# Two weight buffers laid out without unused columns between their rows

**Profiler page.** The page is one execution under the profiler, slowest core; times in us unless marked ns, Lnnn a source line. Parts: engine busy times, 40 slices in busy tenths (PEclk is TensorE's granted clock), DMA queues, the critical chain, the costliest instruction groups (busy, mean ns, idle before and its releaser), DMA issues.

```text
span 1468.1 us, 25592 instructions
## 1 busy us (share of the span) xinstructions
PE 1432.1 (98%) x10700; PEld 1417.0 (97%) x10700; DVE 880.0 (60%) x1128; ACT 640.4 (44%) x825; POOL 29.3 (2%) x62
## 2 busy tenths in 40 slices
PE   7999999999999999999999999999999999999996
PEld 7999999999999989999989999999999999999996
DVE  4555567586655775554575555576775557655544
ACT  4444345344334564443464444453523345544433
POOL 1000000000000000000000000000000000000000
PEclk9999999999999999999999999999999999999998
DMA  7444445544544544444444444445454544444451
GB/s 249 171 171 171 158 160 174 183 172 163 199 156 168 183 151 156 170 171 158 158 158 172 171 171 158 158 158 173 153 207 148 186 146 142 172 171 154 166 174 54
DMA packets 39564, 243.60 MB, mean 166 GB/s; under 512 B 4528, under 2 KB 4544, under 8 KB 15808
## 3 DMA queue, kind: packets, MB, share of 16 engines
q1 hardware_dynamic: 32976, 219.30, 43.0%
q0 software_dynamic: 5936, 22.01, 4.3%
q10 hardware_dynamic: 576, 1.18, 0.2%
HBM read 238.97 MB, written 3.50 MB: 165 GB/s over the span
## 4 chain that ended last, share of the span: by engine, by line
PE 92%; DVE 5%; ACT 1%; issue 1%; DMA 1%; SPq 0%; DVEq 0%
PE ps L373 27%; PE ps L372 27%; PE ps L371 27%; PE ps L552 2%; PE ps L543 2%; PE ps L410 1%; PE ps L415 1%; PE ps L411 1%; DVE wlo L878 1%; DVE y L1027 1%; DVE y L1035 1%; DMA raw<-in_ffn_wu 1%; PE ps L558 1%; DVE xl L1043 1%; ACT whi L651 1%
## 5 line engine op out<-in xcount | busy, mean ns | idle before, releaser
L878 DVE TENSOR_TENSOR wlo<-raw,whi 128x1024 fp32r<-128x1024 f32 x448 | 511.0, 1147 | 371.0 <-ACT whi L651 370.8
L651 ACT CAST whi<-raw 128x1024 fp32r<-128x1024 f32 x448 | 440.2, 985 | 571.6 <-PE ps L373 499.2
L373 PE MATMUL ps<-xh,wlo 128*128 128x288 f32 x1984 | 588.3, 297 | 0.0
L372 PE MATMUL ps<-xl,whi 128*128 128x288 f32 x1984 | 587.7, 296 | 0.0
L371 PE MATMUL ps<-xh,whi 128*128 128x288 f32 x1984 | 587.0, 296 | 0.1
L371 PEld LDWEIGHTS ps<-xh,whi 128*128 128x128 f32 x1984 | 376.2, 190 | 1.2 <-issue 0.3
L373 PEld LDWEIGHTS ps<-xh,wlo 128*128 128x128 f32 x1984 | 374.7, 189 | 0.0
L372 PEld LDWEIGHTS ps<-xl,whi 128*128 128x128 f32 x1984 | 373.9, 188 | 0.7
L371 PE MATMUL ps<-hh,whi 128*128 128x288 f32 (+1 forms) x1088 | 321.3, 295 | 0.0
L373 PE MATMUL ps<-hh,wlo 128*128 128x288 f32 (+1 forms) x1088 | 320.9, 295 | 0.0
L372 PE MATMUL ps<-hl,whi 128*128 128x288 f32 (+1 forms) x1088 | 320.3, 294 | 0.0
(11 more groups left out here) (169 smaller groups left out, 886.7 us busy)
## 6 DMA issues: line engine op xcount, KB each, us to landing
raw<-in_w_in SPq DMA_DIRECT2D x48, 1024.0 KB, 4.9
raw<-in_ffn_wu SPq DMA_DIRECT2D x44, 1024.0 KB, 4.9
raw<-in_ffn_wg SPq DMA_DIRECT2D x43, 1024.0 KB, 4.9
raw<-in_ffn_wd SPq DMA_DIRECT2D x32, 1024.0 KB, 4.9
raw<-in_ffn_wd SPq DMA_DIRECT2D x16, 768.0 KB, 4.2
pool<-in_cache_k POOLq DMA_DIRECT2D x16, 512.0 KB, 4.6
pool<-in_cache_v POOLq DMA_DIRECT2D x16, 512.0 KB, 4.6
raw<-in_w_o SPq DMA_DIRECT2D x8, 1024.0 KB, 5.0
```

The costliest lines, as they stand in the source:

```text
L372: mm(out, wh, ml, start=False, stop=False)
L373: return mm(out, wl, mh, start=False, stop=stop)
L651: s_.copy(whi[:, s, k0:k1, :], raw[:, s, k0:k1, :]).then_inc(hi_ready, 1)
L878: return v.tensor_tensor(out, full, high.bitcast(F32), sub)
```

**Timings so far.**

| | us |
|---|---|
| Time, median of 3 runs | 1468.76 |
| Lowest and highest run | 1467.04, 1469.94 |
| Time of the profiled execution | 1469.94 |
| Its span | 1468.1 |
| TensorE matmuls busy, 10700 of them | 1432.1 (98%) |
| TensorE weight loads busy | 1417.0 (97%) |
| VectorE busy | 880.0 (60%) |
| ScalarE busy | 640.4 (44%) |
| DMA hardware queue 1, share of 16 DMA engines | 43.0% |

**Computes.**

```python
def _swiglu(x, wg, wu, wd):
    return (jax.nn.silu(x @ wg) * (x @ wu)) @ wd

def _layer(x, k_mem, v_mem, conv_buf, lru_buf, h0, W):
    ...
    x = _layernorm(DN_ALPHA * x + 0.5 * _swiglu(x, ffn1_wg, ffn1_wu, ffn1_wd), ln1_g, ln1_b)
    m, new_conv, new_lru_buf, h_last = _mixer(...)   # z = x @ w_in; short conv, RG-LRU and
                                                     # memory attention branches; merged @ w_o
    x = _layernorm(DN_ALPHA * x + m, ln2_g, ln2_b)
    x = _layernorm(DN_ALPHA * x + 0.5 * _swiglu(x, ffn2_wg, ffn2_wu, ffn2_wd), ln3_g, ln3_b)
    return x, new_conv, new_lru_buf, h_last
```

**Change tried.** The two buffers are allocated with rows of 256 instead of 288. Their elements, the order of all instructions and the number of bytes moved stay as they are. The written and read patterns of a half block change from 4 rows of 256 with a step of 288 to 1024 consecutive elements; the start of a 128x128 weight tile in a partition moves from a multiple of 1152 bytes (plus 512 for the second) to a multiple of 1024 (plus 512). Each buffer becomes 2048 bytes shorter in each partition, so all tiles allocated behind both lie 4096 bytes lower.

```diff
@@ -126,9 +126,8 @@
         raw = sb("raw", [P, 2, 8, BC])
-
-        whi = sb("whi", [P, 2, 8, T], F32R)[:, :, :, 0:BC]
-        wlo = sb("wlo", [P, 2, 8, T], F32R)[:, :, :, 0:BC]
+        whi = sb("whi", [P, 2, 8, BC], F32R)
+        wlo = sb("wlo", [P, 2, 8, BC], F32R)
         x = sb("x", [P, KD, T])
```

**Predicted.** TensorE was taken to set the pace, hardly ever waiting for the weight split. With no change from the split or the weight reads, the sum was 1468.8 + 0 = 1469 us; predicted 1468.8 us, between 1463 and 1474.

**Effect.** Run time went up by 0.59%.

With rows of 256 the kernel took 1476.64 us (median of 5 runs, 1473.49 to 1478.96), against 1467.31 us (5 runs, 1466.07 to 1469.94) for the kernel before in the same comparison: a ratio of 1.0059, 95% interval 1.0048 to 1.0072. (The ratios are estimated from all the runs; the quotient of two medians can differ in the third decimal.) It is slower by 0.6%, and outside the predicted range. The execution profiled after took 1473.8 us.

The account below looks back on a forecast made before the run.

Parts of the forecast that it names:

- the weight reads: TensorE's reading of weight tiles: only the address changes, so 132 ns a matmul again, adding 0 us.
- The way to the other side: TensorE's matmuls: new addresses collide more with other engines' accesses, 1 ns each, 10.7 us, giving 1479.5 us; slower 0.12.
- The steps that held: Weight split: gaps cost nothing visible, VectorE 1224 ns and ScalarE 1046 ns again; under 1 of 14.1 us waits could return.

**Why the prediction was wrong.**

It said that nothing would change, 1468.8 us, and the kernel took 1476.64 us, against 1467.31 before.

**The main cause.** With rows of 288 in both the weight buffers and the activations, a weight tile and the moving tile multiplied with it always start at the same place within a 256-byte stretch of a partition, and so in the same half of it. Then a stream of matmuls can run at 131.67 ns from one to the next, and a long stage either does from its start to its end or runs at 132.78 ns throughout: 4422 matmuls in one trace of the kernel before and 4866 in another did, in different stages. With weight rows of 256 against moving rows of 288 the halves agree only for every second row, and every long stage runs at 132.78 ns. 1.11 ns x 4422 to 4866 is 4.9 to 5.4 us. The proof is by two edits in opposite directions: the kernel before with nothing but the tiles behind its weight buffers, the moving tiles among them, 128 bytes higher took 1476.42 us with no fast stage, and the kernel after with moving rows of 320, which puts all tiles into the same half, took 1464.51 us with every long stage fast. Streams of matmuls with no other engine at work show the same two times.

**What is left of the difference.** The two medians lie 9.3 us apart. The 5 runs of the kernel before in that comparison were low by chance, as far as can be told: 28 more executions averaged 1470.0 us (1466.5 to 1474.1), and 14 of the changed kernel 1476.4. Of these 6.4 us the pace gives about 5, if the untraced executions were like the two traced ones, and the granted clock (0.9909 before, 0.9902 after on average, at 1.5 us for each 0.001, as the changed kernel's own executions show) about 1. All set to a clock of 0.990 at that rate, the averages are 1476.7 us for the changed kernel, 1471.4 for the kernel before and 1467.7 for the changed kernel with moving rows of 320: 5.3 and 9.0 us below the first, where the counts of fast matmuls in the traces (4422 to 4866, and 8110, at 1.11 ns) give 4.9 to 5.4 and 9.0. Whether the pace has to do with the clock's part stays open.

**The step that failed: the weight reads.** The prediction said that "a tile is 128 consecutive elements of a partition before and after, only at another address", and expected the same 132 ns a matmul, a term of 0 in its sum. The address is what mattered: the term is 1.11 ns on each matmul that had been fast, about 5 us. The prediction took the pace from two starts five matmuls apart, printed to 0.01 us, which can't tell 131.67 from 132.78, all the less as single distances vary between 125 and 139 ns; two starts 192 apart can (25.28 against 25.49 us). With 10,700 matmuls, 1 ns on half of them is five microseconds, so the pace had to be known to a fraction of 1 ns, and the same trace held both values side by side, 382 and 378 matmuls in 50 us at full clock.

**The way to the other side came near.** The prediction named address collisions that make a matmul 1 ns longer, 10.7 us in all, and gave slower a chance of 0.12. The size per matmul came out (1.11 ns), by luck, as 1 ns was a round figure with no row behind it. Two parts were wrong: it blamed the reads and writes of other engines, where streams with TensorE working alone show the same two times, and it counted all 10,700 matmuls, where only the 4422 to 4866 that had been fast could lose. It also suspected the moving tiles 4096 bytes lower; with rows of 256 and the moving tiles put back at their old addresses the kernel took 1476.50 us, so the move is not the cause.

**The steps that held.** VectorE's split of a half block took 1223 ns against 1224, ScalarE's 1046 ns both times, so gaps between these rows cost neither engine anything; TensorE's longest wait for a low part stayed at 8.7 us against 8.9.

**The engine's two read paths.** The Trainium skill says in "TensorE: Matmul & The Clock Gate", section "Step-by-step: what each phase is for", that the engine has two independent SBUF read ports and that loading the next tile's weights takes no read bandwidth from the running matmul. Taken alone, that gives the place of a weight tile relative to the moving tile no reason to matter. The streams measured here differ by up to 1.7 ns a matmul (131.67 to 133.34) with that place alone; the measurement decides for this pattern of float32 tiles. Whether the reads collide, or something else in the engine falls out of step, no run here shows. Nor does any run show what makes a stream of alternating halves start fast or slow.

**What to carry to other kernels.**

Where TensorE runs back to back, the place of an operand is a cost even if its shape is not: take the pace over hundreds of matmuls, not over a few, and look whether a trace has more than one steady value. For tiles like these (128x128 float32 weights, 288 moving columns) give weight and moving rows steps that are multiples of 256 bytes, and starts that lie a multiple of 256 bytes apart; here that was worth 9 us of TensorE's busy time against the changed kernel (12 us between the medians, 0.8%, the rest with a higher granted clock), and 4.8 us against the kernel before in the same comparison. Nothing here shows how far it holds for other shapes or types. If a kernel's times spread over several microseconds, compare the granted clocks, and the pace of the same stage in two traces, before comparing medians of few runs.

**What the runs showed of the hardware.**

The pace of 128x128 float32 weight tiles with 288 moving columns takes steps of 0.56 ns: 131.67, 132.22, 132.78 and 133.34 ns were seen, at the full granted clock. Summed over the six matmuls of a row of the weights that is 790, 793.3, 796.7 and 800 ns, while single distances vary between 125 and 140 ns. By layout:

- Steps of all rows a multiple of 256 bytes: 131.67 ns in all of 30 streams (five layouts) with weight and moving tiles a multiple of 256 bytes apart; 131.67 in four and 132.22 in two of 6 with 64 bytes more; 133.34 in all of 6 with 128 bytes more.
- Weight rows a multiple of 256 bytes, moving rows 1152 bytes, so that the halves agree on every second row: 132.78 in all of 18.
- Both steps 1152 bytes, so that the halves alternate: either 131.67 or 132.78, twelve times each in 24, where the tiles of a row are in the same half, and 132.77 in all of 12 where they are in opposite halves.

A stream or stage that had settled on one kept it to its end, for up to some 1500 matmuls.
